# First expert block of a mixture-of-experts step: part of its rows by 0/1 products from SBUF, the rest by an early gather

## Chip, cores and metric

The kernel runs on one core of one Trainium2 chip. The metric is device time in microseconds for one execution. Engines are called TensorE (PE in the profile), VectorE (DVE), ScalarE (ACT), GpSimd (POOL) and SyncE (SP, which here only issues transfers).

## The reference

One layer of a streaming encoder over 576 tokens (512 of a prompt, 64 of a running stream), width 1024. What matters here is its second half:

```python
x = x + jnp.concatenate([att, rec], axis=-1) @ w_o
x = x + hier_moe(rmsnorm(x, norm2_g), w_rg, b_rg, w_re, b_re, w_gate, w_up, w_down)

# hier_moe: top-1 of 4 groups, then top-2 of that group's 4 experts, 16 experts in all
for e in range(N_EXPERTS):
    y = (jax.nn.silu(h @ w_gate[e]) * (h @ w_up[e])) @ w_down[e]
    out = out + gates[..., e:e + 1] * y.astype(f32)
```

Each token goes to two experts of one group; the kernel computes only those pairs.

## The kernel before

Tokens lie in five tiles of 128 rows (`NT` = 5, the last with 64). Tile by tile, for t = 0 to 4, the kernel does the recurrence, the output product (`out_part`), the sum into `x` (`add_out`), the second norm (`second_norm` on ScalarE, `rstd` on GpSimd), the normed row tile `h2` (`make_h2`; for the last tile `scale_h2` and later `scale_rows`), which SyncE stores to the DRAM tensor `h2_rows` (`store_h2`, L558), its transpose (`turn_h2`, L1957, copied by ScalarE's `h2T_half`), the routing product (`route`, L1971) and the choice of two experts (`take_logits` and `pick` on VectorE, L1359 to L1395). `h2` has two buffers, so the rows of the last two tiles, 3 and 4, are still in SBUF when the experts begin.

Experts run in blocks of 128 slots. An expert has 96 slots; four experts make three blocks (`PER` = 3), and four turns make twelve blocks. Block 0 of the first turn holds expert 0 in slots 0 to 95 and the first 32 of expert 1 in slots 96 to 127 (`PIECES`).

Which token sits in which slot is found with products. `rank_before` and `rank_own` (L1992, L1996) count the earlier tokens of each expert, `mark_slots` and `mark_blocks` on VectorE turn ranks and choices into 0/1 matrices, and `slots_of` (L2003) multiplies these into bank 5 of PSUM, summed over all five tiles. VectorE adds a constant and writes this as `table_tok` and `table` (`fill`, L1521), 9 pieces each. An entry of `table_tok` is a token number for a filled slot and a large number for an empty one, which the gather skips by its bound.

After that stands, in the program order of each engine:

- GpSimd clears the gather buffer `xg` (L745, three blocks at once), loads the last norm's gain (L750), waits for all five stores of `h2_rows` and gathers blocks 0, 1 and 2 by indirect DMA (L756).
- TensorE issues 30 products that nobody reads (L2069), waits for the gather of block 0, turns it (`turn_half`, L2039) and runs the blocks: gate and up products (L2085), down products of the block before (L2064), turns.
- VectorE, behind the tables, copies ranks out of PSUM (L1532, L1533), forms the router's differences (L1536 to L1542), and only then copies its half of the turned rows to `xT` (`take_x(0)`, L1620).
- ScalarE takes the exponential of those differences (L1047) and then copies its half of `xT` (L1038).
- SyncE loads gate and up weights of experts 0 to 3 beside the last tiles, and the four down weights after the gather of block 0 has landed.

The order on each engine is the order of the program text; engines meet at semaphores only.

## Time and profile before

| | |
|---|---|
| three runs | 492.34, 493.43, 495.17 us (median 493.43) |
| span of the profiled execution | 489.9 us |
| TensorE busy in the span | 440.4 us (90%) |
| VectorE, ScalarE, GpSimd busy | 250.1, 156.5, 91.9 us |
| mean granted TensorE clock | 0.958 |
| moved by DMA | 93.18 MB, 190 GB/s mean |

The span runs from the first to the last instruction of the profiled execution; the three times are device times of other executions and hold what lies around the span too. Busy times of engines overlap, so they do not add up to the span. The chain of waits, which follows the last instruction back to what released it, tells which of them count. The granted clock is the share of TensorE's full 2.4 GHz: 1.00 is that level, 0.50 is 1.2 GHz.

### The profile page before, as it was taken

What the parts mean: (1) busy time and instruction counts of PE and PEld (TensorE: products, weight loads), DVE (VectorE), ACT (ScalarE), POOL (GpSimd) and SP (SyncE); (2) the same over time, 40 slices, a digit from 0 to 9 for tenths busy, and PEclk for the clock granted to TensorE, in tenths of its full rate; (3) what the DMA queues carried; (4) which work ended last, traced back from release to release, by engine and by line L of the source; (5) the groups of instructions that cost most, each with busy time, mean ns of one, the idle gap of its engine ahead of it and who ended that gap; (6) DMA issues with size and microseconds to landing.
All of it is one profiled execution on the core that took longest, in us unless ns stands there. A gap on an engine that the chain in (4) does not pass through costs nothing.

```text
span 489.9 us, 7956 instructions
## 1 busy us (share of the span) xinstructions
PE 440.4 (90%) x3093; PEld 304.1 (62%) x3093; DVE 250.1 (51%) x597; ACT 156.5 (32%) x355; POOL 91.9 (19%) x156
## 2 busy tenths in 40 slices
PE   6999899999999999999999989799999999998200
PEld 5879799887999678778888868333333433433000
DVE  4877715378568436776756468333312112111086
ACT  6664540375244653832413230111011111111021
POOL 4239100201000001010100023201211122122044
PEclk9999999999999999999999995999999999999755
DMA  8905401303000940051011099999999999950394
GB/s 299 224 16 174 172 9 26 146 1 137 36 2 9 255 153 1 22 173 44 0 44 66 1 349 418 343 415 343 397 372 399 424 413 417 416 212 34 122 343 180
DMA packets 31823, 93.18 MB, mean 190 GB/s; under 512 B 8969, under 2 KB 12177, under 8 KB 25649
## 3 DMA queue, kind: packets, MB, share of 16 engines
q1 hardware_dynamic: 27728, 82.81, 46.4%
q0 software_dynamic: 4064, 9.97, 5.3%
q8 instruction: 19, 0.31, 0.3%
q14 instruction: 12, 0.09, 0.1%
HBM read 85.75 MB, written 11.80 MB: 199 GB/s over the span
## 4 chain that ended last, share of the span: by engine, by line
PE 78%; DVE 10%; DMA 6%; ACT 3%; issue 1%; POOL 1%; SPq 0%; POOLq 0%; DVEq 0%; ACTq 0%
PE ps L2085 17%; PE ps L2064 8%; PE ps L1733 8%; PE ps L1735 7%; PE ps L1734 7%; PE ps L1946 3%; PE ps L2039 3%; PE ps L1948 3%; PE ps L1947 3%; DMA pair<-y_pairs 2%; DVE x L1664 2%; PE ps L1971 2%; DMA h_rows<-s_buf 1%; PE ps L1779 1%; ACT s_buf L927 1%
## 5 line engine op out<-in xcount | busy, mean ns | idle before, releaser
L2085 PE MATMUL ps<-we_gu,xT 128*32 128x512 f32 x768 | 84.9, 594 | 0.7 <-ACT xT L1038 0.6
L2085 PEld LDWEIGHTS ps<-we_gu,xT 128*32 128x32 f32 x768 | 24.5, 110 | 52.3 <-issue 50.2
L1733 PE MATMUL ps<-hT_hi,w_hi 128*128 128x288 f32 x160 | 48.5, 303 | 1.6 <-DVE w_lo_q L1108 0.8
L2064 PE MATMUL ps<-we_d,hhT 128*32 128x512 f32 x384 | 43.5, 592 | 1.3 <-DVE hhT L1649 1.3
L1640 DVE TENSOR_TENSOR hh<-sg,ps 128x256 f32<-128x256 f32 x12 | 5.1, 421 | 70.3 <-ACT sg L1054 70.3
L1733 PE MATMUL ps<-w_hi,hT_hi 128*128 128x512 f32 x96 | 38.8, 405 | 0.1
L1734 PE MATMUL ps<-w_lo,hT_hi 128*128 128x512 f32 x96 | 37.5, 390 | 0.0
L1733 PEld LDWEIGHTS ps<-hT_hi,w_hi 128*128 128x128 f32 x160 | 30.1, 188 | 5.0 <-issue 2.5
L1054 ACT ACTIVATE sg<-ps 128x256 f32<-128x256 f32 x12 | 4.6, 384 | 86.6 <-PE ps L2085 86.6
L2064 PEld LDWEIGHTS ps<-we_d,hhT 128*32 128x32 f32 x384 | 13.0, 110 | 29.0 <-issue 29.0
L854 ACT ACTIVATE w_hi<-ring,g_col 128x512 fp32r<-128x512 f32 (+1 forms) x48 | 28.7, 678 | 0.1
L1735 PE MATMUL ps<-hT_hi,w_lo 128*128 128x288 f32 x96 | 28.3, 295 | 0.0
L1111 DVE SCALAR_TENSOR_TENSOR w_lo<-ring,g_col,w_hi 128x512 fp32r<-128x512 f32 (+1 forms) x40 | 25.4, 701 | 0.0
L1625 DVE COPY y<-ps 128x512 f32<-128x512 f32 x12 | 8.3, 692 | 33.4 <-PE ps L2064 33.4
L1947 PE MATMUL ps<-w_lo,mix_hi 128*128 128x512 f32 x64 | 25.0, 390 | 0.0
L1734 PE MATMUL ps<-hT_lo_a,w_hi 128*128 128x288 f32 x80 | 23.6, 295 | 0.0
L1734 PE MATMUL ps<-hT_lo_b,w_hi 128*128 128x288 f32 x80 | 23.6, 295 | 0.0
L732 POOL COPY qbd<-qa 64x256 f32<-64x256 f32 x18 | 8.0, 444 | 80.6 <-PE ps L1779 44.7
L663 POOL TENSOR_SCALAR ms<-osq 128x4 f32<-128x4 f32 (+1 forms) x5 | 1.0, 193 | 110.6 <-ACT logf L956 110.6
L1733 PEld LDWEIGHTS ps<-w_hi,hT_hi 128*128 128x128 f32 x96 | 18.0, 188 | 5.7 <-issue 1.2
L2039 PEld LDWEIGHTS ps<-ident,xg 128*128 128x128 f32 x104 | 12.6, 194 | 13.1 <-issue 10.1
L1734 PEld LDWEIGHTS ps<-w_lo,hT_hi 128*128 128x128 f32 x96 | 18.1, 188 | 3.2
(389 smaller groups left out, 957.7 us busy)
## 6 DMA issues: line engine op xcount, KB each, us to landing
we_gu<-in_w_gate SPq DMA_DIRECT2D x16, 1024.0 KB, 9.2
we_gu<-in_w_up SPq DMA_DIRECT2D x16, 1024.0 KB, 11.0
we_d<-in_w_down SPq DMA_DIRECT2D x16, 1024.0 KB, 10.5
ring<-in_w_in SPq DMA_DIRECT2D x4, 2048.0 KB, 7.9
pair<-y_pairs SPq DMA_DIRECT2D x8, 512.0 KB, 7.6
ring<-in_w_in SPq DMA_DIRECT2D x3, 1024.0 KB, 8.2
x_first<-in_x_p SPq DMA_DIRECT2D x4, 512.0 KB, 9.8
x<-in_x_p SPq DMA_DIRECT2D x4, 512.0 KB, 3.7
```

What stands on the lines that cost most here:

```text
L854: act.activation(w_split(k, w_high(k, c)), w_raw(k, c), ACT.Copy, scale=gain).then_inc(w_hi_done, 1)
L1111: ins = dve.scalar_tensor_tensor(out, w_raw(k, c), g1_col[:, c:c + 1], hi, ALU.mult, ALU.subtract)
L1664: dve.scalar_tensor_tensor(x[0:r, t, :], pair[0:r, t, i * D:(i + 1) * D], gates[0:r, i, t:t + 1], x[0:r, t, :], ALU.mult, ALU.add).then_in ...
L1733: pe.matmul(out, stationary[0], moving[0], start=c == 0, stop=False)
L1734: pe.matmul(out, stationary[0], moving[1], start=False, stop=False)
L1735: last = pe.matmul(out, stationary[1], moving[0], start=False, stop=c == KC - 1)
L1946: pe.matmul(out, mix_hi[:, c, 0:r], w_h, start=c == 0, stop=False)
L1947: pe.matmul(out, mix_hi[:, c, 0:r], w_l, start=False, stop=False)
L1948: last = pe.matmul(out, mix_lo[:, c, 0:r], w_h, start=False, stop=c == KC - 1)
L2039: last = pe.transpose(ps[:, 1 + half, (c % 4) * P:(c % 4 + 1) * P], xg[:, b, c:D:KC], ident[:, :])
L2064: last = pe.matmul(ps[cols, 4 + 2 * (b % 2) + half, :], hhT[:, f, cols], we_d[u][:, f, 512 * half:512 * half + 512], start=f == 0, stop=f ...
L2085: last = pe.matmul(ps[cols, 0, :], xT[:, c, cols], we_gu[u][:, :, c, :], start=c == 0, stop=c == KC - 1)
```

## The change

The rows of the first expert block come from two places: those of tiles 0 to 2 from DRAM, those of tiles 3 and 4 from SBUF.

- The slot products of tiles 0 to 2 move ahead of the routing of tile 3. When they are done, VectorE makes a table for block 0 alone (`early_tok`) from what stands in bank 5 by then, and GpSimd gathers block 0 from the first 384 rows of `h2_rows`, ahead of the last tile's row scale. Slots of tokens in tiles 3 and 4 stay zero.
- VectorE makes, for tiles 3 and 4, a 0/1 matrix of row against slot of block 0 (`mark_own`, `own_hot`).
- TensorE sums three products into banks 1 and 2 (`own_part`): the gathered rows times the identity, then tile 3 of `h2` times its matrix, then tile 4. This stands in front of the total rank and of the slot products of tiles 3 and 4. The 30 unread products and the turns of block 0 go away.
- The table is filled in the order of blocks 1, 2, 0. The normal gathers are now those of blocks 1 and 2.
- SyncE loads the down weights of expert 0 once tiles 0 to 3 are stored, and the other three after the gather of block 1.
- The buffer clear is split: block 0 early, blocks 1 and 2 after the row scale of tile 4. The total rank moves to bank 3.

Names of new semaphores are left out of the diff, and lines around the changed ones where they tell nothing.

```diff
@@ -298,6 +298,8 @@
...
         assert (NT - 1) * 2 * P <= 2 * BW and BW + 2 * P <= 6 * KVW
+        own_hot = at("own_hot", [P, 2, P], F32, qbd_at)
+        early_tok = at("early_tok", [P, 1], I32, qbd_at + 2 * P * 4)
         block_hot = at("block_hot", [P, NT, 2, 2, NE], F32R, end_attention)
...
@@ -474,7 +478,9 @@
...
-            return ps[:, 6, (t - NT + 1) * NE:(t - NT + 2) * NE] if t >= NT - 1 else ps[:, 4, t * NE:(t + 1) * NE]
+            if t == NT:
+                return ps[:, 3, 0:NE]
+            return ps[:, 6, 0:NE] if t == NT - 1 else ps[:, 4, t * NE:(t + 1) * NE]
...
@@ -591,10 +597,12 @@
...
             sp.wait_ge(out_stored, 16 * 4)
-            for t in range(NT):
+            for t in range(NT - 1):
                 sp.wait_ge(h2_stored[t], 16)
-            sp.wait_ge(gathered[0], 16)
-            for u in range(UNROLL):
+            expert(0, 0, 2, 3)
+            sp.wait_ge(h2_stored[NT - 1], 16)
+            sp.wait_ge(gathered[1], 16)
+            for u in range(1, UNROLL):
                 expert(u, u, 2, 3)
...
@@ -734,38 +742,44 @@
...
+            def gather(b, tokens, rows=TOK):
+                pool.indirect_dma_start(
+                    xg[:, b, :], None, h2_dram[0:rows, :], bass.IndirectOffsetOnAxis(ap=tokens, axis=0),
+                    bounds_check=rows - 1, oob_is_err=False).then_inc(gathered[b], 16)
             for t in range(NT):
...
                     rstd(1, t - 1, 1, 1.0 / D, ssq2_ready, rstd2_ready)
+            pool.wait_ge(out_ready, 2 * NT)
+            pool.memset(xg[:, 0, :], 0.0).then_inc(xg_clear, 1)
+            pool.wait_ge(early_ready, 1)
+            pool.wait_ge(xg_clear, 1)
+            for t in range(NT - 2):
+                pool.wait_ge(h2_stored[t], 16)
+            gather(0, early_tok[:, :], (NT - 2) * P)
             rstd(1, NT - 1, 1, 1.0 / D, ssq2_ready, rstd2_ready, rows=rows_of(NT - 1))
-            pool.wait_ge(out_ready, 2 * NT)
-            pool.memset(xg[:, :, :], 0.0).then_inc(xg_clear, 1)
+            pool.memset(xg[:, 1:PER, :], 0.0).then_inc(xg_clear, 1)
...
                 pool.dma_start(gf_bc[:, cols], io["gf"][cols].partition_broadcast(P)).then_inc(stored[b], 16)
-            pool.wait_ge(xg_clear, 1)
-            for t in range(NT):
+            pool.wait_ge(xg_clear, 2)
+            for t in range(NT - 2, NT):
                 pool.wait_ge(h2_stored[t], 16)
-            def gather(b, tokens):
-                pool.indirect_dma_start(
-                    xg[:, b, :], None, h2_dram, bass.IndirectOffsetOnAxis(ap=tokens, axis=0),
-                    bounds_check=TOK - 1, oob_is_err=False).then_inc(gathered[b], 16)
...
-            for s in range(PER):
-                pool.wait_ge(table_ready, s + 1)
+            for s in range(1, PER):
+                pool.wait_ge(table_ready, s)
                 gather(s, table_tok[:, s:s + 1])
-            pool.wait_ge(table_ready, PER + 1)
+            pool.wait_ge(table_ready, PER)
...
@@ -984,7 +998,7 @@
...
                     act.wait_ge(h2_turned, t - 1)
-                squares = h2[0:r, t % 2, :] if t < NT - 1 else xg[0:r, 0, :]
+                squares = h2[0:r, t % 2, :] if t < NT - 1 else xg[0:r, 1, :]
                 act.activation(squares, x[0:r, t, :], ACT.Square,
...
@@ -1403,10 +1417,23 @@
...
+            def mark_own(t):
+                r = rows_of(t)
+                mine = scratch[0:r, 188 + 2 * (t % 2):190 + 2 * (t % 2)]
+                dve.wait_ge(rank_ready, t + 1)
+                chain(dve.scalar_tensor_tensor(mine, rank_cols(t)[0:r, 0:2], 1.0, both[0:r, t, 0:2], ALU.add, ALU.mult))
+                for b, u, rank, rows, slot in PIECES:
+                    if b == 0:
+                        last = dve.tensor_scalar(own_hot[0:r, t - NT + 2, slot:slot + rows],
+                                                 iota_p[0:r, 1 + rank:1 + rank + rows], mine[:, u:u + 1], None,
+                                                 ALU.is_equal)
+                last.then_inc(own_hot_ready, 1)
             def mark_slots(t):
...
                 mine = scratch[0:r, 0:2 * NE].rearrange("p (i e) -> p i e", i=2)
-                dve.wait_ge(rank_ready, (NT - 2, NT - 1, NT + 1)[max(t - NT + 3, 0)])
+                dve.wait_ge(rank_ready, max(t + 1, NT - 2))
                 chain(dve.tensor_tensor(mine, picks[0:r, t, :, :],
...
@@ -1501,15 +1528,23 @@
...
             add_out(NT - 1, 1)
+            dve.wait_ge(early_slots_ready, 1)
+            for b, u, rank, rows, slot in PIECES:
+                if b == 0:
+                    last = dve.tensor_scalar(early_tok[slot:slot + rows, :], ps[rank:rank + rows, 5, NE + u:NE + u + 1],
+                                             float(NOWHERE // 2), None, ALU.add)
+            last.then_inc(early_ready, 1)
             scale_h2(NT - 1)
...
             pick(NT - 2)
-            mark_blocks(NT - 2)
             scale_rows(NT - 1)
...
             pick(NT - 1)
+            mark_own(NT - 2)
+            mark_own(NT - 1)
+            mark_blocks(NT - 2)
+            mark_slots(NT - 2)
             mark_blocks(NT - 1)
-            mark_slots(NT - 2)
             mark_slots(NT - 1)
...
@@ -1523,14 +1558,17 @@
...
-            for b in range(PER):
-                fill(table_tok, 5, range(NE, 2 * NE), 0, b).then_inc(table_ready, 1)
+            for b in (1, 2, 0):
+                last = fill(table_tok, 5, range(NE, 2 * NE), 0, b)
+                if b:
+                    last.then_inc(table_ready, 1)
             fill(table, 5, range(0, NE), 0).then_inc(table_ready, 1)
...
             dve.tensor_copy(rank_v[:, 0:NT - 1, :], ps[:, 4, 0:(NT - 1) * NE].rearrange("p (t e) -> p t e", e=NE))
-            dve.tensor_copy(rank_v[:, NT - 1:NT + 1, :], ps[:, 6, 0:2 * NE].rearrange("p (t e) -> p t e", e=NE))
+            dve.tensor_copy(rank_v[:, NT - 1, :], rank_cols(NT - 1))
+            dve.tensor_copy(rank_v[:, NT, :], rank_cols(NT))
             top_g = scratch[:, 0:NT]
...
@@ -2002,7 +2040,9 @@
...
                                      block_hot[0:r, t, i, :, :].rearrange("p v e -> p (v e)"),
-                                     start=t + i == 0, stop=t == NT - 1 and i == 1)
+                                     start=t + i == 0, stop=t >= NT - 3 and i == 1, skip_group_check=t > NT - 3)
+                if t == NT - 3:
+                    last.then_inc(early_slots_ready, 1)
                 if t == NT - 1:
...
@@ -2014,23 +2054,51 @@
...
             turn_h2(NT - 2)
+            for t in range(NT - 2):
+                slots_of(t)
             route(NT - 2)
...
             route(NT - 1)
-            for t in range(NT - 3):
-                slots_of(t)
             pe.wait_ge(picks_ready, NT - 1)
...
             rank_before(NT - 1)
+            def own_part(half, part):
+                if part:
+                    r = rows_of(NT - 3 + part)
+                    pe.wait_ge(own_hot_ready, part)
+                    if part == 2:
+                        pe.wait_ge(h2_ready, NT + 1)
+                else:
+                    pe.wait_ge(gathered[0], 16)
+                for c in range(4 * half, 4 * half + 4):
+                    out = ps[:, 1 + half, (c % 4) * P:(c % 4 + 1) * P]
+                    first_one = part == 0 and c % 4 == 0
+                    if part:
+                        last = pe.matmul(out, h2[0:r, (NT - 3 + part) % 2, c:D:KC], own_hot[0:r, part - 1, :],
+                                         start=False, stop=True, skip_group_check=True)
+                    else:
+                        last = pe.matmul(out, xg[:, 0, c:D:KC], ident[:, :], start=first_one, stop=True,
+                                         skip_group_check=not first_one)
+                return last
+            own_part(0, 0)
+            own_part(1, 0)
             pe.wait_ge(picks_ready, NT)
...
             last_rows = rows_of(NT - 1)
+            own_part(0, 1)
+            own_part(1, 1)
+            own_part(0, 2).then_inc(x_turned_a, 1)
+            own_part(1, 2).then_inc(x_turned_b, 1)
             pe.matmul(rank_cols(NT), ones[:, :], before[:, NT - 1, :], start=True, stop=False)
...
                       stop=True).then_inc(rank_ready, 1)
-            for t in range(NT - 3, NT):
+            for t in range(NT - 2, NT):
                 slots_of(t)
...
@@ -2065,11 +2133,6 @@
...
-            for _ in range(30):
-                pe.matmul(ps[:, 3, 0:2 * P], decay_m[:, 0, :], decay_m[:, :, :], start=True, stop=True)
-            pe.wait_ge(gathered[0], 16)
-            turn_half(0, 0, x_turned_a)
-            turn_half(0, 1, x_turned_b)
             def group_of_blocks(i):
...
                     s = PER * i + b
```

## Rows read from the trace of the kernel before

**Rows 1.** The cores' spans with their mean granted clock.
```profile
core 0: 489.9 us, clock 0.958
```

**Rows 2.** The chain that ended last: start us, us, what; 290 to 450 us.
```profile
296.77 7.32 DMA h_rows<-s_buf
...
305.12 4.95 DMA xg<-h_rows,table_tok
...
311.52 7.07 PE ps L2085 x64
...
439.90 7.08 PE ps L2085 x64
```

**Rows 3.** Timeline of ScalarE: start, us, line, tiles, count [idle before <-releaser].
```profile
306.64 0.23 ACT L1047 ACTIVATE rb<-rb 128x25 f32<-128x25 f32 x1 [12.05 <-DVE rb L1542]
310.87 0.60 ACT L1038 ACTIVATE xT<-ps 128x512 f32<-128x512 f32 x1 [4.01 <-PE ps L2039]
```

**Rows 4.** Timeline of VectorE, 290 to 307 us.
```profile
290.28 1.22 DVE L1337 TENSOR_TENSOR s_buf<-x,g_bc 64x1024 f32<-64x1024 f32 x1
...
295.78 0.18 DVE L1395 TENSOR_TENSOR before<-before,both 128x16 f32<-128x16 f32 x1
...
302.04 1.56 DVE L1521 TENSOR_SCALAR table_tok<-ps 96x4 int32<-96x4 f32 x9 [0.70 <-PE ps L2003]
303.63 1.53 DVE L1521 TENSOR_SCALAR table<-ps 96x4 int32<-96x4 f32 x9
...
306.44 0.17 DVE L1542 TENSOR_TENSOR rb<-rt 128x5 f32<-128x5 f32 x1
```

**Rows 5.** Timeline of TensorE's matmuls, single lines from 250 to 457 us.
```profile
250.82 1.05 PE L1880 MATMUL ps<-vf,hT_f 128*128 128x128 f32 x8
...
290.86 1.96 PE L1971 MATMUL ps<-w_route,pt 128*128 128x20 f32 x16 [1.17 <-ACT pt L995]
292.75 0.71 PE L1957 MATMUL ps<-ident,s_buf 64*128 64x64 f32 x8
294.64 1.48 PE L1971 MATMUL ps<-w_route,pt 128*64 128x20 f32 x16 [1.17 <-ACT pt L995]
...
296.92 0.59 PE L1992 MATMUL ps<-before,ones 128*128 128x16 f32 x2
...
297.77 0.59 PE L1992 MATMUL ps<-before,ones 128*128 128x16 f32 x2
...
301.93 5.37 PE L2069 MATMUL ps<-decay_m 128*128 128x256 f32 x30
310.12 1.16 PE L2039 MATMUL ps<-ident,xg 128*128 128x128 f32 x8 [2.82 <-DMA xg<-h_rows,table_tok]
...
453.00 3.64 PE L2064 MATMUL ps<-we_d,hhT 128*32 128x512 f32 x32 [1.26 <-DVE hhT L1649]
```

**Rows 6.** Timeline of GpSimd, the clear of the gather buffer.
```profile
292.69 2.65 POOL L745 MEMSET xg<- 128x3072 f32 x1
```

**Rows 7.** DMA queue of the page, and issues from 296 and 311 us: KB, us to landing.
```profile
q0 software_dynamic: 4064, 9.97, 5.3%
...
g_bc<-in_gf POOLq DMA_DIRECT2D x1, 256.0 KB, 6.4
...
we_d<-in_w_down SPq DMA_DIRECT2D x2, 1024.0 KB, 12.0
xg<-h_rows,table_tok POOLq DMA_INDIRECT x1, 9.1
```

**Rows 8.** Windows: length, busy PE, PEld, DVE, ACT, POOL, granted clock, DMA share, GB/s.
```profile
294.60:296.00 1.40, 1.36 (x16) 1.36 (x16) 1.33 (x6) 0.00 (x0) 0.73 (x1) 0.70 1.08 456
296.00:297.00 1.00, 1.00 (x7) 0.96 (x5) 0.97 (x4) 0.00 (x0) 0.00 (x0) 0.50 1.01 418
...
305.00:306.00 1.00, 1.00 (x9) 1.00 (x8) 0.93 (x6) 0.00 (x0) 0.88 (x1) 0.80 0.94 393
...
458.00:460.00 2.00, 0.00 (x0) 0.00 (x0) 0.00 (x0) 0.00 (x0) 0.97 (x1) 0.75 0.08 29
```

More of the change, by code:

```diff
@@ L374, in program @@
         table_ready, steer_ready, xg_clear = sem("table_ready"), sem("steer_ready"), sem("xg_clear")
+        early_slots_ready, early_ready, own_hot_ready = (
+            sem(n) for n in ("early_slots_ready", "early_ready", "own_hot_ready"))
         expert_in, down_in = sems("expert_in", UNROLL), sems("down_in", UNROLL)
```

## Prediction, made from the kernel before alone

> **What bounds the kernel now.** I read the span of the core first [rows 1], then the chain of work that ended last [rows 2], then the timelines of ScalarE, VectorE, TensorE and GpSimd between 288 and 312 us [rows 3 to 6], the DMA issues [rows 7] and the granted clock by stretches [rows 8]. From 311.52 to the end of the twelfth expert block the chain is TensorE without a break: 7.07 us of gate and up products in the first block and the same 7.07 us in a block near the end [rows 2]. So a change ahead of the experts is worth what it moves the start of that first product, 311.52 us; nothing behind it absorbs a shift, and nothing behind it is made shorter by this change. Before 311.52 the chain is a round trip through DRAM: the last tile's rows are stored in 7.32 us (from 296.77), gathered in 4.95 us (from 305.12), turned and copied [rows 2]. The change goes at this round trip.
>
> The second thing to see is what runs beside that round trip. The token table cannot be begun before all slot products are done: VectorE starts on it at 302.04, spends 1.56 us on the token table, 1.53 us on the pair table and the rest up to 306.61 on rank copies and router differences [rows 4]. ScalarE then takes the exponential at 306.64, having waited for VectorE until then, and only behind that, in program order, stands its copy of xT; VectorE's half of xT stands behind the table in the same way. Today this costs nothing: ScalarE's copy waits another 4.01 us, for the gathered rows [rows 3]. That 4 us is the whole cover of the table work.
>
> **The change, part by part.**
>
> *The early table (added).* TensorE does the slot products of tiles 0 to 2, six records, where it stood idle after turning tile 3 and ahead of its 290.86 routing product; at 0.12 us a record (1.96 us for sixteen [rows 5]) they take 0.7 us and end near 290.6. VectorE waits for them, then makes two table entries (1.56/9 = 0.17 us each [rows 4]) until 291.0. Queued behind that wait is the scaling of tile 4, 290.28 plus 1.22 us before [rows 4], now done by 292.25; who waits for it is the turn of tile 4, which TensorE does not reach before 292.75 [rows 5]. Cost 0, with 0.5 us of cover; without it, the overrun.
>
> *The early gather (moved ahead, GpSimd).* Clearing one third of the 2.65 us memset [rows 6] takes 0.9 us from 288.8, so the gather is issued at 291.1, after the early table. The row scale of tile 4 is queued behind it and ends near 293.4 instead of 292.7; its user is busy with the routing choice until 295.96 [rows 4]. Cost 0. The remaining 1.8 us of memset runs from 293.4 to 295.2, in a stretch that the full memset filled already. The landing is the open price. Queue q0 moved 9.97 MB in 4 KB rows but for 0.5 MB, about 96 rows each for 12 gathers and 12 scatters [rows 7]; three tiles hold two thirds of the tokens, so about 64 rows, 262 KB. The first gather now takes 4.95 us [rows 2], but ran while the bulk loads were ending; the one issued in a saturated stretch took 9.1 us, and 256 KB on the same queue in the saturated stretch at 297 us took 6.4 [rows 7]. Landing between 296.0 and 300.2; I take 7.3 us, the store of the same size in that stretch [rows 2], hence 298.4.
>
> The Trainium skill prices such a transfer lower: "DMA: Bandwidth & Descriptors", section "Anatomy of one DMA — SWDGE (gpsimd) path", gives about 2 us plus the bytes at 436 GB/s, an estimate of 2.6 us here. By it the gather would land ahead of TensorE and the sum below would be 1.0 us smaller; the rows here, 4.95 to 9.1 us, disagree.
>
> *The products from SBUF (added, TensorE, in front of the table).* Routing of tile 4 ends at 296.1 [rows 5]. Three rank products follow, six records; at the half clock that holds from 296 [rows 8] two products from 296.92 to 297.77 took 0.85 us, 0.21 us a record [rows 5], so 297.4. TensorE then waits for the early gather, and the last rank product, the totals, the slot products of tiles 3 and 4 and with them the whole table are queued behind this wait. From 298.4 come 24 products of 128x128 float32, each of which shows as two records, as a rank product does: 48. At the full clock eight such records take 1.05 us, 0.13 each [rows 5]; at the half clock between 0.23 (the ratio of the small ones, 0.21 to 0.12) and 0.26; I take 0.26. The clock fell in 294.6 to 296 and came back in the slice 305 to 306, after the 30 keep-warm products from 301.93 [rows 5, 8], which the change removes. The new products take that part: I let it return 4 us into them, at 302.4. Sixteen records: 298.4 + 4.2 = 302.6; last rank product 0.3, 302.9; its marks on VectorE, three instructions of some 0.2 us, are done by 303.7 and hidden behind the next sixteen; 32 records of 0.13 = 4.2, so 307.1. Then totals and slot products, eight records of 0.12 and the wake-up, 1.2 us: VectorE starts its table at 308.3, against 302.04, 6.3 us later.
>
> *What is late next.* The table chain is 306.61 - 302.04 = 4.57 us [rows 4] plus one copy more, 0.1: 313.0. Then the exponential 0.23 and ScalarE's copy of xT 0.60 with their gaps [rows 3]: first expert product at 313.95. The rows themselves were ready at 307.1, and wait. **+2.4 us.**
>
> *The clock again.* TensorE has nothing from 308.2 to 313.95. It kept the full clock through the empty 2.82 us up to 310.12, but lost it between 458 and 460 after its last product had ended at 456.64 [rows 5, 8]. An idle of 5.7 us should lose it, and the products that kept it warm are gone. The first block then begins at the half clock; a stretch at half costs half its length. With a stretch as long as I allowed above, 4 us, it is **+2.0 us**; the ends are 0 (no fall) and 3.5 (all 7.07 us at half).
>
> *Hidden or nothing.* One down load goes out at 299 instead of 310; the other three wait for the second gather, issued near 309.1 and landed by 314 to 318. Such loads took 12 us in the median of two [rows 7], and the first down product is reached some 15 us after 313.95: cost 0, with little to spare. Blocks 1 and 2 are gathered beside the first block as now. Removed: 8 turns of 1.16 us in all [rows 5] and 30 keep-warm products, neither on the new path.
>
> **Sum.** 311.52 + 2.4 + 2.0 is 4.4 us on a span of 489.9, 494.3. The times shown have their median 3.5 us above that span; I leave that as it is: 493.43 + 4.4 = 497.8 us.
>
> **Rivals.**
> - *The clock holds before the first block.* The fall comes late or is soon made good. For it: 2.8 empty us did no harm. Against: twice that is empty now. It gives the start alone, +0 to +2.4: 493.4 to 495.8, at most +0.5%.
> - *The clock never falls at all*, because six slot products fill the hole at 290. For it: that hole is where TensorE thinned out. Against: they are few and small. With a gather by 297.4, 48 records at 0.13 and the rank product end at 304.0, VectorE starts at 305.2, first expert product at 310.8: -0.7, 492.7.
> - *Late gather, late clock.* Landing at 300.2 and the clock back at 305 put the first expert product at 316.3, and all of block 0 runs at half: 493.43 + 4.8 + 3.5 = 501.7. Read so, the change would not do what it says: the early gather is no earlier than its reader. The gathers of 9.1 us speak for it, the smaller number of rows against.
> - *Faster: the table does not hold up xT.* If the copies followed the own products at once, the first product would stand at 307.1 + 0.7 = 307.8: -3.7, 489.7. It needs the exponential and the tables to be done by 307, so VectorE's table to start before 302.5, which is before the own products end even at full clock throughout. The program order of both engines [rows 3, 4] speaks against it. It decides only if the own products cost under a third of my 8.7 us.
>
> **Chances.** Forecast 0.60, late gather 0.12, clock holds 0.16, never falls 0.06, faster 0.06. A measurement of this kernel can tell about 0.5% (2.5 us) from no change. Slower by more: 0.60 + 0.12 = 0.72; within: 0.16 + 0.06 = 0.22; faster by more: 0.06. The range, 492.6 to 501.8, takes in both ends of the gather and of the clock and leaves out the faster case and the last tails.
>
> **What would show it.** In the changed kernel: ScalarE's copy of xT released by its own exponential or VectorE's router difference, not by TensorE; the start of VectorE's table near 308; a hole of over 5 us on TensorE ahead of the first expert product, and a granted clock of 0.50 behind it; the early gather landing near 298.4 and the last own product near 307. If VectorE starts its table before 304, or the copies do not wait for it, I am wrong.

## The result and the profile after

The changed kernel takes 503.15 us in the median of four runs (502.88 to 504.41), the kernel before 492.88 in the four beside them. The ratio is 1.019, its 95% interval 1.016 to 1.023: **slower by 1.9%**, 10.3 us in the medians. The profiled execution spans 501.4 us against 489.9 [rows 1], 11.5 us more, as the one of the kernel before is at the short end of its executions; its mean granted clock is 0.947 against 0.958.

The chain that ended last, after (start us, us, what), answers to [rows 2]:

```profile
291.38 9.01 DMA xg<-h_rows,early_tok
300.43 4.19 PE ps L2084 x16
304.62 0.32 PE ps L2034 x2
304.94 8.11 PE ps L2081 x32
...
314.13 1.09 PE ps L2041 x4
315.24 0.15 DVE table_tok L1556
...
319.88 0.23 ACT rb L1061
320.11 0.49 ACT xT L1052
320.64 9.20 PE ps L2148 x64
...
331.38 7.00 PE ps L2148 x64
```

The store of the last tile is gone from it, as the change intends. In its place stand the early gather, 9.01 us, the sixteen records on the gathered rows (L2084), the 32 records on the rows in SBUF (L2081), 8.11 us, and behind them the table (a record is one line of TensorE's trace; each of these float32 products shows as two): VectorE begins it at 315.24 where it began at 302.04 before [rows 4], and what was covered then lies in the open now. The first expert product starts at 320.64 instead of 311.52, 9.12 us later; its block takes 9.20 us instead of 7.07, 2.13 more. That is 11.25 of the 11.5 us. The next block takes 7.00 us, and behind it nothing differs that matters.

The timeline of VectorE, which answers to [rows 4]; the bracket is the idle time before, and what released it:

```profile
315.24 1.56 DVE L1556 TENSOR_SCALAR table_tok<-ps 32x4 int32<-32x4 f32 x9 [7.86 <-PE ps L2041]
316.81 1.53 DVE L1556 TENSOR_SCALAR table<-ps 96x4 int32<-96x4 f32 x9
```

And that of ScalarE, against [rows 3]:

```profile
319.88 0.23 ACT L1061 ACTIVATE rb<-rb 128x25 f32<-128x25 f32 x1 [25.46 <-DVE rb L1580]
320.01 0.58 ACT L1052 ACTIVATE xT<-ps 128x512 f32<-128x512 f32 x1
```

VectorE waits 7.86 us for the slot products, which stand behind the own products on TensorE. ScalarE's copy of xT has no wait of its own left: before, it waited 4.01 us for the turned rows [rows 3]; now it follows the exponential at once.

Windows of the same trace (length; busy PE, PEld, DVE, ACT, POOL; granted clock; DMA share; GB/s), to be held against [rows 8]:

```profile
303.00:304.00 1.00, 1.00 (x6) 1.00 (x6) 0.00 (x0) 0.00 (x0) 0.00 (x0) 0.50 1.03 410
304.00:305.00 1.00, 1.00 (x6) 0.75 (x5) 0.02 (x1) 0.00 (x0) 0.00 (x0) 0.76 0.99 397
...
308.00:309.00 1.00, 1.00 (x5) 0.88 (x5) 0.00 (x0) 0.00 (x0) 0.00 (x0) 1.00 0.99 410
...
311.00:312.00 1.00, 1.00 (x6) 1.00 (x6) 0.00 (x0) 0.00 (x0) 0.00 (x0) 0.66 0.06 25
312.00:313.00 1.00, 1.00 (x6) 0.78 (x5) 0.00 (x0) 0.00 (x0) 0.00 (x0) 0.50 0.02 8
```

The number to see is the count of records in a slice: six at the granted clock of 0.50 (303 to 304, on the gathered rows), and five at 1.00 (308 to 309, on the rows in SBUF); both read every eighth column. The own products do not get faster when the clock doubles. And the clock, back at about 304.5, falls again at about 311.3 (0.66 in the slice), while TensorE is busy without a gap; the last totals and slot products (313.05 to 315.22), the hole and the first 4.3 us of the first block then lie at half clock (0.50 up to 324, 0.76 from 324 to 326).

### The profile page after: what moved, and what is told of

It reads as the page before. It is cut to its first block, busy times and chain, and to the rows that moved or that the text cites. A ratio compares the mean times of both kernels' runs of the same rounds, so it can differ in the third digit from the quotient of the medians.

```text
span 501.4 us, 7989 instructions
## 1 busy us (share of the span) xinstructions
PE 447.4 (89%) x3103; PEld 309.2 (62%) x3103; DVE 251.7 (50%) x606; ACT 156.3 (31%) x355; POOL 92.6 (18%) x157
## 4 chain that ended last, share of the span: by engine, by line
PE 78%; DVE 11%; DMA 5%; ACT 3%; issue 1%; POOL 1%; SPq 0%; POOLq 0%; DVEq 0%; ACTq 0%
PE ps L2148 17%; PE ps L2132 8%; PE ps L1771 8%; PE ps L1773 7%; PE ps L1772 7%; PE ps L1984 3%; PE ps L1986 3%; PE ps L1985 3%; PE ps L2107 3%; DMA xg<-h_rows,early_tok 2%; DMA pair<-y_pairs 2%; PE ps L2081 2%; DVE x L1702 2%; PE ps L1817 1%; ACT s_buf L941 1%
## 5 line engine op out<-in xcount | busy, mean ns | idle before, releaser
L2148 PE MATMUL ps<-we_gu,xT 128*32 128x512 f32 x768 | 87.0, 606 | 5.9 <-ACT xT L1052 5.9
L1058 ACT ACTIVATE y<-ps 128x512 f32<-128x512 f32 x12 | 7.2, 597 | 39.1 <-PE ps L2132 39.1
```

Source lines behind the costliest of these rows:

```text
L2148: last = pe.matmul(ps[cols, 0, :], xT[:, c, cols], we_gu[u][:, :, c, :], start=c == 0, stop=c == KC - 1)
```

## Experiments

My theory after the result had four terms: the own products are read in a way that costs 0.25 us a record at either clock; they stand ahead of the slot products and so of the table; the early gather is slowed by weight loads in flight; and the first block starts at the half clock. Each run takes out one.

**The copies ahead of the table.** `take_x(0)` on VectorE ahead of the table, on ScalarE ahead of the exponential:

```diff
+            take_x(0)
             act.wait_ge(route_diff, 1)
             act.activation(rb[:, :, :], rb[:, :, :], ACT.Exp).then_inc(route_exp, 1)
-            take_x(0)
...
+            take_x(0)
             dve.wait_ge(slots_ready, 1)
```

> The changed kernel with one move: both copies of block 0's turned rows to xT stand ahead of the table (VectorE) and of the exponential (ScalarE). Theory (the table chain of 5.4 us stands between the slot products and the first expert product): the first expert product starts at about 315.3 instead of 320.6, released by TensorE's own slot products, and the whole is 5 us shorter. Rival (the rows, not the table, come late, or something else fills the hole): the start moves by less than 1 us. The own products keep their 12.3 us in both.

Measured: 498.33 us, 1.0095 of before (1.0072 to 1.0118), so 4.8 us less than the change. Timeline of TensorE:

```profile
305.43 8.31 PE L2080 MATMUL ps<-own_hot,s_buf 128*128 128x128 f32 x32
...
315.28 0.61 PE L2040 MATMUL ps<-block_hot,slot_hot_b 64*128 64x32 f32 x2
315.81 9.46 PE L2147 MATMUL ps<-we_gu,xT 128*32 128x512 f32 x64
```

The first expert product follows the slot products without a hole, 4.83 us earlier than in the change. So the table chain was the wait. In this execution the granted clock was 0.50 through all 32 records, though TensorE's program is that of the change up to there, and came back only at about 320.7; they took 8.31 us, against 8.11 in the change at 1.00 for most of them.

**The slot products ahead of all parts.** Same products, other order:

```diff
-            own_part(0, 0)
-            own_part(1, 0)
             pe.wait_ge(picks_ready, NT)
             rank_own(NT - 1)
-            own_part(0, 1)
...
             for t in range(NT - 2, NT):
                 slots_of(t)
+            own_part(0, 0)
+            own_part(1, 0)
+            own_part(0, 1)
...
```

> The changed kernel with TensorE's last rank product, the total and the slot products of tiles 3 and 4 ahead of the own products. Theory (the table is only late because it is queued behind the early gather and the own products): VectorE starts its table near 302.5 instead of 315.2, the table chain ends near 307.5 beside the own products, which run from about 302.5 to 315, and the first expert product starts near 315.7, released by the own products: 5 us shorter. Rival (VectorE's or ScalarE's chain is late for another reason): start above 319.

Measured: 496.62 us, 1.0065 (1.0043 to 1.0086), 6.5 us less than the change. Timeline of ScalarE:

```profile
307.99 0.23 ACT L1061 ACTIVATE rb<-rb 128x25 f32<-128x25 f32 x1 [12.93 <-DVE rb L1580]
313.24 0.60 ACT L1052 ACTIVATE xT<-ps 128x512 f32<-128x512 f32 x1 [5.03 <-PE ps L2081]
```

The table is covered again: the exponential runs at 307.99, and ScalarE's copy waits 5.03 us for TensorE. The own products take 8.02 us from 307.19, the first expert product starts at 315.15 and its block takes 8.36 us. What is left over the kernel before is the own products themselves, and a clock that is half for a part of the block (0.60 from 314 to 316, 0.55 from 316 to 318), though TensorE was busy without a hole from 304 on.

**The own products read contiguous columns.** In each of these products the rows are the stationary operand: TensorE loads them first, which the trace shows as a weight load (PEld), and then the 0/1 matrix passes through. The change loads every eighth column of `h2`, a step of 32 bytes. This version multiplies other columns, so the rows of block 0 are not the reference's:

```diff
-  last = pe.matmul(out, h2[0:r, (NT - 3 + part) % 2, c:D:KC], own_hot[0:r, part - 1, :],
+  last = pe.matmul(out, h2[0:r, (NT - 3 + part) % 2, c * P:(c + 1) * P], own_hot[0:r, part - 1, :],
```

(and the same for `xg`, L2084).

> The changed kernel with the stationary side of the own products read as 128 adjacent columns instead of every eighth; block 0 then multiplies the columns of its rows in another order, so its rows of the output differ. Theory (a float32 record whose stationary side is read in steps of 32 bytes costs 0.25 us at either clock): the 32 records of tiles 3 and 4 take 4.2 us instead of 8.1, and the clock does not fall among them; the whole is 4 to 5 us shorter. Rival 1 (the engine runs at half there whatever the profile grants): 8.1 us stay. Rival 2 (0/1 matrices as the moving side keep the clock down): the granted clock falls again within these products.

Measured: 498.94 us, 1.0111 (1.0090 to 1.0133). Its TensorE timeline, the weight loads of L2081 (minimum, median, maximum ns) in the change and then in this version, and a window:

```profile
305.01 4.03 PE L2081 MATMUL ps<-own_hot,s_buf 128*128 128x128 f32 x32
...
315.78 9.97 PE L2148 MATMUL ps<-we_gu,xT 128*32 128x512 f32 x64 [5.44 <-ACT xT L1052]
```

```profile
L2081 PEld LDWEIGHTS ps<-own_hot,s_buf x32: 309/334/336, 304.9 to 312.4; 128*128 128x128 f32 x16, 64*128 64x128 f32 x16
```

```profile
L2081 PEld LDWEIGHTS ps<-own_hot,s_buf x32: 183/188/192, 305.0 to 308.7; 128*128 128x128 f32 x16, 64*128 64x128 f32 x16
```

```profile
308.00:310.00 2.00, 2.00 (x17) 1.80 (x15) 0.00 (x0) 0.00 (x0) 0.00 (x0) 1.00 1.04 434
```

The 32 records take 4.03 us, 0.13 each, which is the price the prediction had given them. The same weight load took 334 ns (median) in the change and 188 here. The first product starts 4.86 us earlier than in the change, though the gathered rows came 0.57 later: 4.15 us are the 32 records (8.18 us in the timeline of the change), 0.43 the sixteen ahead of them (3.76 us against 4.19, both at the half clock), and 0.86 the totals and slot products behind, which now lie at the full clock (308.97 to 310.33, 1.36 us against 2.22). The clock falls here too, at about 311.4; the products are done by then, and TensorE has been empty since 310.33. The median is 4.2 us below the change.

**Steps of 4 and of 2 elements.** The same edit with `h2` and `xg` read in steps of 16 and of 8 bytes; block 0 is not the reference's here either.

> The changed kernel with the stationary side of the own products read in steps of 4 elements (16 bytes) instead of 8 (32 bytes); block 0 multiplies its columns in another order, so its rows of the output differ. If the price is that of crossing 16-byte lines, as the Trainium skill has it (SBUF - State Buffer), steps of 4 cost as steps of 8, 0.25 us a record at the full clock. If it grows with the step alone: between 0.13 and 0.25.

> The same with steps of 2 elements (8 bytes): two reads fall into one 16-byte line. If two reads to a line are enough, as the Trainium skill has it (SBUF - State Buffer), the 32 records from SBUF cost 0.13 us each, 4.1 us, as with adjacent columns; if every step costs, more.

Measured, without an interval: 504.0 and 498.11 us; the 32 records took 8.03 us in steps of 16 bytes and 4.46 in steps of 8. Weight loads of L2081, at 16 bytes and then at 8:

```profile
L2081 PEld LDWEIGHTS ps<-own_hot,s_buf x32: 306/327/329, 305.0 to 312.5; 128*128 128x128 f32 x16, 64*128 64x128 f32 x16
```

```profile
L2081 PEld LDWEIGHTS ps<-own_hot,s_buf x32: 192/194/331, 305.2 to 309.2; 128*128 128x128 f32 x16, 64*128 64x128 f32 x16
```

A step of 8 bytes reads as contiguous columns do (its first few records fell in the half clock, hence 4.46); a step of 16 costs as much as the kernel's 32. Its sum alone does not say so, as the clock there was 0.50 until about 309.5; but the ten weight loads from 309.7 to 311.8, at 1.00, took 326 ns each. The Trainium skill has the rule, "SBUF — State Buffer", section "Specifications (TRN2)": lines of 16 bytes, full bandwidth only with at least two accesses to each line, and a penalty for each crossing to a new one. For these products the runs agree: two float32 in a line, 0.13 us a record; one, 0.25. It does not hold for all reads in this kernel: the turns (L2039 before), which read the same step of 32 bytes but are transposes, have weight loads of 193 ns in the median, nearly all at the full clock. Why they are spared is open.

**Products that nobody reads in the hole ahead of the first block.**

```diff
             for t in range(NT - 2, NT):
                 slots_of(t)
+            for _ in range(30):
+                pe.matmul(ps[:, 7, 0:2 * P], decay_m[:, 0, :], decay_m[:, :, :], start=True, stop=True)
```

> The changed kernel with 30 products that nobody reads between the last slot products and the first expert product, as the kernel before had them. Theory (the first block's 9.20 us against 7.07 are the half clock after the hole): the first block takes 7.1 to 7.6 us at a granted clock of 1.00, its start stays at 320.6, the whole is 1.6 to 2.1 us shorter. Rival (the first block is slow for another reason, its weights or transfers): 9.2 us stay.

Measured: 501.83 us, 1.0172 (1.0148 to 1.0195), 1.3 us less than the change; the intervals of the two overlap, so the trace has to tell.

```profile
315.10 5.54 PE L2104 MATMUL ps<-decay_m 128*128 128x256 f32 x30
320.62 7.07 PE L2150 MATMUL ps<-we_gu,xT 128*32 128x512 f32 x64
```

The start is the change's and the block is back at 7.07 us, with the clock back at about 319, among the unread products. So the 2.13 us of the block are the clock, about the size that the prediction gave them.

**The gather with fewer loads beside it.** First the store ahead of the gate and up weights of experts 2 and 3, and these behind the early gather; then those of expert 1 as well:

```diff
             sp.wait_ge(out_ready, 2 * NT)
-            expert(2, 2, 0, 2)
             store_h2(NT - 1)
+            sp.wait_ge(gathered[0], 16)
+            expert(2, 2, 0, 2)
             expert(3, 3, 0, 2)
```

> The changed kernel with SyncE's order turned: the last tile's store first, and the gate and up loads of experts 2 and 3 only after the early gather has landed. Theory (the early gather takes 9.0 us because it shares the DMA engines with those loads): it lands near 296.4, 5 us after its issue, before TensorE asks for it at 297.8; the first expert product starts 2.5 to 3 us earlier than in the changed kernel (near 318) and the whole is as much shorter. Rival (the gather's time is its own: address generation, 4 KB rows, skipped rows): 9 us stay, no gain.

> As e_hold, but the gate and up loads of expert 1 are held too, so that nothing but what is left of expert 0's and two small stores runs beside the early gather. Theory (the gather's 9.0 us, 7.2 with experts 2 and 3 held, is sharing with bulk loads): 3 to 4.5 us, landing near 295; TensorE then does not wait for it and the own products begin at 297.8, 0.8 us earlier than with e_hold. Rival (7 us is its own time): 7 us stay.

Measured: 501.84 us, 1.0166 (1.0144 to 1.0188), and 501.39, 1.0165 (1.0139 to 1.0191). The gather's issue to landing in the change, then in the second version, and two windows of that:

```profile
xg<-h_rows,early_tok POOLq DMA_INDIRECT x1, 9.0
```

```profile
xg<-h_rows,early_tok POOLq DMA_INDIRECT x1, 4.1
```

```profile
306.00:308.00 2.00, 2.00 (x10) 2.00 (x9) 0.00 (x0) 0.00 (x0) 0.00 (x0) 1.00 1.02 422
308.00:310.00 2.00, 2.00 (x9) 1.82 (x8) 0.00 (x0) 0.00 (x0) 0.00 (x0) 0.50 0.99 414
```

The same gather takes 9.0 us with the weights of experts 0 to 2 issued ahead of it, 7.2 with those of experts 0 and 1, 4.1 with expert 0's alone. With 4.1 TensorE does not wait for it any more: the sixteen records follow the rank products at 297.63. The first expert product starts at 319.04 and 317.70, 1.6 and 2.9 us earlier than in the change, the first of them less than expected, as its gather landed at 298.56 and not near 296.4. The medians lie 1.3 and 1.8 us lower, which the intervals do not set apart from the change. The windows show the clock fall at 308, again with TensorE busy throughout.

**Putting it together.** The version that holds the loads of experts 2 and 3, with the gathered rows turned by eight transposes instead of sixteen records, and ranks, totals and slot products between them and the own products:

```diff
-   skip_group_check=not first_one)
+   skip_group_check=not first_one, is_transpose=True)
...
             for t in range(NT - 2, NT):
                 slots_of(t)
+            own_part(0, 1)
+            own_part(1, 1)
+            own_part(0, 2).then_inc(x_turned_a, 1)
+            own_part(1, 2).then_inc(x_turned_b, 1)
```

> The changed kernel with all that its slow steps suggest and that leaves the result alone: loads held as in e_hold; the gathered rows turned in transpose mode (8 records instead of 16); last rank product, total and slot products of tiles 3 and 4 between the gathered rows and the own products. The 32 records from SBUF keep their strided reads. Theory: gathered part 297.8 to 300, ranks and slots to 303, own products at 0.25 us a record to 311, table hidden: first expert product near 311.5, as in the kernel before, and the time within 0.5% of it, the clock deciding (7.1 to 9.5 us for the first block). Rival (a term is missing in my account): over 314.

Measured: 495.13 us, 1.0035 (1.0020 to 1.0051).

```profile
298.70 1.97 PE ps L2085 x8
...
304.30 8.12 PE ps L2082 x32
312.42 8.12 PE ps L2149 x64
```

The 8.12 us of own products lie bare now, and the block is 1.05 us over its 7.07. So the last step: ScalarE, idle there, copies the rows of the two tiles into the order in which they are read. The copy lies where three of the down weights go later; their loads now wait for the own products.

```diff
+            for i in range(2):
+                t = NT - 2 + i
+                act.wait_ge(h2_ready, NT - 1 + 2 * i)
+                act.activation(own_rows[0:rows_of(t), i, :].rearrange("p (c j) -> p c j", c=KC),
+                               h2[0:rows_of(t), t % 2, :].rearrange("p (j c) -> p c j", c=KC),
+                               ACT.Copy).then_inc(own_rows_ready, 1)
...
-  last = pe.matmul(out, h2[0:r, (NT - 3 + part) % 2, c:D:KC], own_hot[0:r, part - 1, :],
+  last = pe.matmul(out, own_rows[0:r, part - 1, c * P:(c + 1) * P], own_hot[0:r, part - 1, :],
```

> The version j_best_of with one change: ScalarE, idle from 294.4 us, copies the rows of the last two token tiles into a buffer in the order in which the 32 own products read them, so that these read contiguous columns; the three down loads that later use that buffer's place wait for the own products. Theory (the stride, the table's place and the slowed gather are the whole miss): the own products start at 304.2 as there, run at 0.24 us a record until the clock returns near 307.9 and at 0.13 behind that, so they end at 310.0 to 310.4 instead of 312.4; the first expert product starts then, 1.2 to 1.5 us earlier than in the kernel before (311.52), its block takes 7.1 to 8.2 us; 491.7 to 493.3 us, 0 to 0.4% shorter than the kernel before. Rival (something else holds the first product, ScalarE's exponential behind its copies or a weight load): the first product stays at 311 or later, and the time within 0.2% of j_best_of.

Measured: 491.13 us, 0.9972 (0.9948 to 0.9997): **below both kernels**, but below the kernel before only by 0.3%, with an interval that just leaves out no change; its span is 488.7.

```profile
304.38 6.17 PE L2089 MATMUL ps<-own_hot,own_rows 128*128 128x128 f32 x32
310.47 7.07 PE L2156 MATMUL ps<-we_gu,xT 128*32 128x512 f32 x64
```

The first product starts 1.05 us ahead of the kernel before. The own products take 6.17 us and not 4.0, as the clock is at 0.50 until about 309 (0.50 from 306 to 308, 0.76 from 308 to 310); their weight loads took 333 ns before that and 188 behind it.

**Fillers in the empty holes at 290 to 299.** To that version 18 unread products: 4 ahead of the routing of tile 3, 8 ahead of that of tile 4, 6 ahead of the gathered rows.

> The version m_contig_best with 18 products that nobody reads put into TensorE's empty holes: 4 ahead of the routing of tile 3, 8 ahead of the routing of tile 4, 6 ahead of the products on the gathered rows. Theory (the clock falls at 294 to 296 because TensorE is empty for 1.1 us there, and the path up to the table runs at half clock for it): the granted clock stays at 1.00 through 294 to 300, ranks and gathered part take half, the table starts at 302 instead of 304.3, the own products take 4.0 us and the first expert product starts at 306.5 to 308.5 and runs its block at 7.07 us; 488.5 to 490.5 us, 0.6 to 1% shorter than the kernel before. Rival (the clock falls there whatever fills the holes, or the fillers are too few): the clock shows 0.50 from 295 as before, the fillers delay the routing by up to 0.8 us, and the time is that of m_contig_best or up to 0.2% longer.

Measured: 490.92 us, 0.9958 (0.9939 to 0.9978), which can't be told from the version without them. Windows:

```profile
291.00:292.00 1.00, 1.00 (x11) 1.00 (x11) 0.82 (x1) 0.79 (x2) 0.50 (x1) 1.00 1.11 463
292.00:293.00 1.00, 1.00 (x9) 0.96 (x10) 0.11 (x1) 0.00 (x0) 1.00 (x1) 0.78 1.10 418
293.00:294.00 1.00, 1.00 (x9) 0.88 (x9) 0.90 (x5) 0.07 (x1) 0.83 (x4) 0.50 0.88 369
```

The clock fell, at about 292.6, with TensorE busy 0.97 of the slice from 290 to 291 and the whole of the next two. The theory that these holes bring it down fell with it.

**The kernel before, with its own round trip shortened.** Three attempts without the change, since its chain was a store and a gather slowed by loads as well. The store ahead of expert 2's weights and expert 3's behind the gather; both experts' behind the gather; and the store issued by ScalarE, with expert 3's behind the gather:

```diff
-            expert(2, 2, 0, 2)
             store_h2(NT - 1)
-            expert(3, 3, 0, 2)
+            expert(2, 2, 0, 2)
...
             sp.wait_ge(gathered[0], 16)
-            for u in range(UNROLL):
+            for u in range(2):
+                expert(u, u, 2, 3)
+            expert(3, 3, 0, 2)
+            for u in range(2, UNROLL):
                 expert(u, u, 2, 3)
```

> The kernel before, with SyncE's order alone turned: the last tile's store ahead of the loads of expert 2, the loads of expert 3 behind the gather of block 0 and the first two down loads. Theory (store and gather are long because they share queue and DMA engines with bulk loads): the store takes about 2.7 us instead of 7.3, so the table at 302.4 releases the gather; it lands near 306.5, the first expert product starts near 308, 3 us earlier, and the whole is 2 to 3 us shorter than before. Rival (the loads put off come late for a later block): TensorE waits for weights in blocks 1 to 4, and the gain is lost or turned round.

> The kernel before with the last tile's store first and the loads of experts 2 and 3 held until the gather of block 0 has landed. Theory (the 7.4 us gather of h_store_first shared with the loads of expert 2): gather from 303.7 to 307 or 308, first expert product near 310 at the full clock, 1.5 us earlier than the kernel before and 3 us earlier than h_store_first: 0.3 to 0.6% shorter. Rival (10 us of idle transfers are missed later): TensorE waits for weights in the first two turns and the time is as before or longer.

> The kernel before, with the last tile's store issued by ScalarE as soon as its rows are written, and the gate and up weights of the fourth expert block loaded after the first block's gather and the first two down loads; nothing else moves. Theory (what the first block waits for in the kernel before is the store and then the gather, each slowed by weight loads that are in flight beside them): the store lands near 300, about 4 us after it is issued, so that the table still ends it at 303.6; the gather then takes 4.1 to 5.5 us, as in the runs in which little was in flight, lands at 307.8 to 309, and the first expert product starts at 309.4 to 310.6 instead of 311.5 at the full clock; TensorE waits for no weights; 491 to 492 us, 0.2 to 0.5% shorter than the kernel before. Rival: the second and third block's weights are still in flight at 303.6, so the gather takes 7 us as before: within 0.2% of the kernel before. A second rival: the loads put off arrive late, and TensorE waits for them by 1 us or more: slower than before.

Measured: 493.30 us, 0.9994 (0.9976 to 1.0012); 496.54, 1.0059 (1.0038 to 1.0080); 492.62, 0.9973 (0.9956 to 0.9989). The gather in the chain of the first and of the third, and between them what TensorE waited for in the second (us in total, times, longest):

```profile
303.66 7.41 DMA xg<-h_rows,table_tok
```

```profile
PE ps L2087 <- DMA we_gu<-in_w_up: 5.2, 2, 3.9
```

```profile
305.62 4.39 DMA xg<-h_rows,table_tok
```

The first gained 1.5 us at the store and lost 2.5 at the gather, now beside expert 2's loads: no change in the median. The second gathered in 4.19 us, had its first product at 309.39, 2.1 us early, and paid 5.2 us of waiting for the weights put off. The third is shorter by 0.3%, but not for the reason given: its store took 7.5 us all the same, the gather was issued no earlier than before, and in the profiled execution the first product stands at 311.69, against 311.52. Where its 1.1 us come from is not shown.

## Why the prediction was right or wrong

It had the sign and the path: the table holds up the copies of xT, and the first expert product moves back. The time, 503.15 us, lies outside its range of 492.6 to 501.8. Step by step, from the chain of the change above:

| step | predicted | measured |
|---|---|---|
| early gather issued | 291.1 | 291.38 |
| early gather landed | 298.4 | 300.39 |
| sixteen records on gathered rows | 4.2 us | 4.19 us |
| 32 records on tiles 3 and 4 | 4.2 us | 8.11 us |
| totals and slot products to the table | 1.2 us | 2.2 us |
| VectorE starts the table | 308.3 | 315.24 |
| table to first expert product | 5.65 us | 5.40 us |
| first block over its 7.07 us | +2.0 us | +2.13 us |

- **The step that failed is the price of the own products**, "32 records of 0.13 = 4.2". It took the row of L1880 [rows 5], which reads contiguous columns, for products that read every eighth; they took 8.11 us, 0.25 a record, 3.9 us more. The contiguous version shows it, at 4.03 us, and the 8 and 16 byte steps show where the price turns. Nothing in the trace of before has a two-record product on strided rows; the prediction gave this term one value and no upper end, where the code showed the step.
- **The gather was mis-sized.** It landed 2.0 us late, 0.3 of it from the issue: 7.3 us taken, 9.01 measured, and 300.39 is just beyond the upper of the two bounds. The prediction took the duration of a store in that stretch, where the row for a gather among bulk loads said 9.1 [rows 7]. That weight loads in flight set it is shown by 4.1, 7.2 and 9.0 us.
- **Totals and slot products** took 1.0 us more, since the clock fell among the own products. The prediction let the clock come back 4 us into the products and hold. It came back so, at about 304.5 with products from 300.43, but that was luck: with the same program on TensorE, the version with the copies first had no return before 320.7. And it did not hold. With contiguous reads all of these are done before it falls, so the stride is what brought them behind the fall.
- These three, 6.9 us, are all but 0.2 us of the miss in the span, 501.4 against a sum of 494.3. The predicted and the measured time lie only 5.35 us apart, as the median of before stood 3.5 us above its profiled span and that of after 1.75.
- **The clock of the first block had the right size and the wrong reason.** The prediction let TensorE keep the full clock up to the hole and lose it there. It fell at about 311.3, among the own products, 4 us ahead of the hole; and in the version with the slot products first, which has no hole, the block was still 1.29 us over its 7.07. That the clock then stayed at half for 4.3 us of the block, where the prediction allowed 4, is luck: +2.13 against +2.0. What holds of that step is that unread products in the hole bring the clock back before the block.
- **Right:** the early table and the row scale cost nothing; the table holds xT up, with the 5.4 us of its chain in the open (the copies put first take 4.8 us back); no wait for the down weights, TensorE's only waits behind the first block being 1.3 us for the turned hidden rows (`hhT`), as before, and 0.4 for xT.
- **The rivals.** The late gather with the late clock, given 0.12, came nearest: landed at 300.4, clock back in the slice from 304 to 305. By the prediction's own prices it starts the first product near 315.9, not 316.3. Its 501.7 lacked the 3.9 us of the stride and the 1.0 us of the totals, and had the block at 3.5 us over where 2.13 came. That the clock holds or never falls is excluded by the windows of this execution. The faster case asked for the exponential by 307; it came at 319.88. Copies put first alone do not make it either: 315.81.
- The price of the Trainium skill that was weighed there, "DMA: Bandwidth & Descriptors", "Anatomy of one DMA — SWDGE (gpsimd) path", an estimate of 2.6 us, disagrees with all three measured gathers, the 4.1 us one with the fewest loads included.

## What to carry to other kernels

Price a product by a row with the same operand layout, not only the same shape: here the step between its columns doubled it at the full clock, and a reordering copy on an idle engine took the kernel from 1.0035 to 0.9972 of the kernel before. When work is put in front of a table or a total, look for what waited under its cover. A transfer taken off the chain pays only if its replacement does not run beside the bulk loads, and loads put off must still land before their reader.

## What the runs showed of the hardware that was not expected

- A float32 128x128 product whose stationary rows are read in steps of 16 or 32 bytes takes 0.25 to 0.26 us a record at a granted clock of 1.00 and of 0.50 alike; with contiguous columns it takes 0.13 at 1.00 and 0.235 at 0.50 (3.76 us for the sixteen on the gathered rows). So the stride nearly doubles the time at the full clock and adds a tenth at the half one. The weight loads show the same: 334 ns strided and 188 contiguous at 1.00, 338 and 333 at 0.50. The turns, single records that read the same 32-byte step, take 1.16 us for eight at the full clock, against 1.05 for the contiguous products of [rows 5]: there the step costs little.
- A TensorE that is busy without a hole does not keep its clock by that alone. It fell from 1.00 to 0.50 at about 311.3 in the change, at 308 with only expert 0's loads beside the gather, and at 292.6 with the holes filled, each time at a busy share of 1.00. Strided own products are not needed for a fall: with the holes filled it came at 292.6, far ahead of them. The contiguous version, in which it came at 311.4, settles nothing here, as TensorE had been empty since 310.33. What decides it was not separated.
